# Sample tile third in the first layer, cache attention between expert slots

### What is the reference?

```python
def peer(...):                       # per row: 8 heads x 16 experts of 16384
    u = u_emb[idx]; v = v_emb[idx]   # 128 rows of 1024 floats, each
    act = gelu(einsum("td,thkd->thk", xb, u))
    return einsum("thk,thkd->td", g * act, v)
...
ckv = rmsnorm(h_kv @ w_dkv, g_ckv); kr = rope(h_kv @ w_kr)   # latent 256, rotary 32
cq = rmsnorm(h @ w_dq, g_cq); q = (cq @ w_uq)                # 512, then 16 x 96
q_lat = einsum("blhd,chd->blhc", q_nope, w_ukv[..., :64])
# prompt: causal attention over its own 512 rows, in blocks of 128
# sample: each of 8 rows over 2048 cached rows (16 pages of 128) and itself
s = (q_lat . cache_ckv + q_pe . cache_kr) * SM_SCALE
o = softmax(s) . cache_ckv;  y = (o . w_ukv[..., 64:]) @ w_o
```

### Which lines change?

The order of tiles in layer one becomes 0, 1, 4, 2, 3. The attention inputs of the sample rows stand beside tile 2's slots, before those of blocks 0 and 1, and block 2's beside tile 3's. The latent queries, the cache attention (now with two cache buffers and one of each work buffer, one sequence every 11 slots) and the first part of the merge stand between tile 3's slots; POOL issues the cache's gathers between the expert gathers. The rest of the merge, block 3's inputs, and the key and value products stand in one list after the last slot (`middle`). The work buffers of the cache lie where `w_dkv`, `w_dq` and `w_uq` had been, so these three are loaded a second time; `w_kt` is loaded during tile 3.

```diff
+        TILE_ORDER = (0, 1, 4, 2, 3, 5, 6, 7, 8, 9)
+        INPUT_ORDER = (4, 0, 1, 2, 3)
...
+        LATENT_STEPS = [("qpads", 0), ("qlat", 0), ("qlcopy", 1), ("qlturn", 2), ("qlturned", 3), ("nscore", 4),
+                        ("nscored", 5)]
+        CACHE_STEPS = [("cturn", 0, 0, 1, 1, 2, 2, 3, 3, 4), ("ccopy", 1, 1, 2, 2, 3, 3, 4, 4, 5), ("cscore", 5),
+                       ("cmax", 6), ("cexp", 7), ("cpturn", 8), ("cpcopy", 8), ("cpv", 9), ("cacc", 10)]
+        MERGE_STEPS = [("mgturn", 0), ("mgmin", 1), ("mgexp", 1), ("mgsum", 2), ("mgext", 3), ("mgsw", 4),
+                       ("mgacc", 5), ("mgoo", 6)]
+        CACHE_FIRST, CACHE_PITCH = 34, 11
 
...
-                beside[45].append(("amods", P, 1))
-                beside[138].append(("amods", NB, 2))
-                for j, m0 in enumerate((48, 75, 102, 132)):
-                    for step, *ms in ATTENTION_STEPS:
+                beside[56].append(("amods", NB, 1))
+                beside[72].append(("amods", P, 2))
+                for j, m0, steps in ((4, 57, SAMPLE_STEPS), (0, 82, ATTENTION_STEPS), (1, 103, ATTENTION_STEPS),
+                                     (2, P + 4, ATTENTION_STEPS)):
+                    for step, *ms in steps:
                         for i, m in enumerate(ms):
                             beside[m0 + m].append((step, j, i))
-                for step, *ms in SAMPLE_STEPS:
-                    for i, m in enumerate(ms):
-                        beside[138 + m].append((step, 4, i))
+                for step, m in LATENT_STEPS:
+                    beside[P + 29 + m].append((step,))
+                for b in range(NB):
+                    m0 = P + CACHE_FIRST + CACHE_PITCH * b
+                    beside[P + 29 + 4 * b if b < 2 else m0 + 10 - 2 * CACHE_PITCH].append(("cload", b))
+                    for step, *ms in CACHE_STEPS:
+                        for i, m in enumerate(ms):
+                            beside[m0 + m].append((step, b, i) if step in ("cturn", "ccopy") else (step, b))
+                for step, m in MERGE_STEPS:
+                    beside[P + 121 + m].append((step,))
 
...
+                coming = {0: (1,), 1: (4, 2), 4: (), 2: (3,), 3: ()}[t] if layer == 0 else (t + 1,) if t < 9 else ()
...
+                if t in (2, 3):
+                    for m in range(P):
+                        extra[m] += beside[P * (t - 2) + m]
                 for m in range(slots_of(t)):
                     plan += extra[m] + [("slot", t, m)]
+            if layer == 0:
+                plan += middle()
+                return plan
             plan += [("out", t0 + 4, 0), ("added", t0 + 4)]
...
+        def middle():
+            plan = [("out", 3, i) for i in range(4)] + [("added", 3)]
+            plan += [("asq", 3, 0), ("amean", 3, 0), ("aroot", 3, 0), ("anorm", 3, 0), ("anorm", 3, 1), ("mgot",),
+                     ("mgolt",), ("aturn", 3, 0), ("acopy", 3, 0), ("aturn", 3, 1), ("acopy", 3, 1), ("mgval",),
+                     ("adkv", 3, 0), ("adkv", 3, 1), ("mgov",), ("alsq", 3, 0)]
+            plan += [("adq", 3, i) for i in range(4)]
+            plan += [("alsq", 3, 1), ("mgovt",), ("mgots",), ("almean", 3, 0), ("alroot", 3, 0), ("alat", 3, 0),
+                     ("alat", 3, 1), ("alturn", 3, 0), ("alcopy", 3, 0), ("alturn", 3, 1), ("alcopy", 3, 1), ("krope",)]
+            for q in range(4):
+                plan.append(("kprod", q))
+            for q in range(4, 8):
+                plan += [("kcopy", q - 4), ("kprod", q)]
+            plan += [("kcopy", q) for q in range(4, 8)]
+            plan += [("vprod", 0), ("vcopy", 0), ("vprod", 3), ("vcopy", 3)]
+            plan += [("auq", 3, i) for i in range(6)]
+            plan += [("aqcopy", 3, 0), ("arot", 3, 0), ("arot", 3, 1), ("sproj",), ("sout",), ("ahturn", 3, 0),
+                     ("ahturn", 3, 1), ("ahcopy", 3, 0), ("vprod", 1), ("vcopy", 1), ("vprod", 2), ("vcopy", 2),
+                     ("masks",)]
             return plan
 
...
+        o = WDKV
+        CKA = o; o += ROWK
+        CKRA = o; o += ROWR
+        KRS = o; o += 512
+        PB = o; o += 512
+        PTB = o; o += 512
+        o = WUQ
+        KTS = o; o += 2 * PAST
         ACC = o; o += NB * KVL
...
+                store(2)
+                sp.wait_ge(s_pr, 2 * turn_of(2) + 2)
+                sp.dma_start(at(WKT, NH * KVL, 0, NOPE), a["w_kt"]).then_inc(s_again, 16)
                 latent_store(2)
                 queries_spill(2)
-                for m in (2, 3, 4):
-                    n_ = slot_no(4, m)
-                    sp.wait_ge(freed[n_ % RING], n_ // RING + 1)
-                mod_rows(NB, s_mm1)
-                gains(NB)
...
+            def attention_sync():
+                sp.dma_start(at(GAP, D), mod_dram[0:1, 8 * D:9 * D].partition_broadcast(P)).then_inc(s_mw, 16)
+                sp.wait_ge(s_hin, 10)
+                sp.wait_ge(s_rst[1], row_no(STORES, "peer0", 3))
+                sp.wait_ge(s_rst[0], row_no(STORES, "peer0", 2))
+                sp.dma_start(at(WV, 2 * NH * VH), a["w_v"]).then_inc(s_wglu, 16)
+                sp.wait_ge(s_tx, 10)
+                sp.dma_start(at(WK, 2 * NH * NOPE), a["w_k"]).then_inc(s_wk, 16)
+                sp.wait_ge(s_qsp, 48)
...
+            def cache_rows(b):
+                rows = at(SUB + 1, NB).bitcast(I32)
+                if b == 0:
+                    pool.wait_ge(s_pix, 1)
+                    pool.wait_ge(s_tqh, turn_of(2) + 1)
+                elif b == 1:
+                    pool.wait_ge(s_ql, 2)
+                else:
+                    pool.wait_ge(s_cpv, b - 1)
+                for dst, n_, src in ((CK[b % 2], ROWK, "cache_kv"), (CKR[b % 2], ROWR, "cache_kr")):
+                    pool.indirect_dma_start(at(dst, n_), None, a[src],
+                                            bass.IndirectOffsetOnAxis(ap=rows[:, b:b + 1], axis=0)
+                                            ).then_inc(s_ck[b % 2], 16)
...
+            def first_gathers():
+                total, k = NTILE * P + SGRP, RING
+                for ahead in range(RING):
+                    first_gather(ahead)
+                for what, *which in PLAN[0]:
+                    if what == "cload":
+                        cache_rows(*which)
+                    elif what == "krope":
+                        rotary_keys()
+                    elif what == "slot" and k < total:
+                        first_gather(k)
+                        k += 1
...
-            peer_gathers(0)
-            attention_pool()
+            first_gathers()
             blocks_pool()
```

More of the change, by code:

```diff
@@ L285, in row_no @@
             for q in passes[:passes.index(stage) + 1]:
-                for m in (4, 0, 1, 2, 3) if q == "residual" else range(5):
+                for m in {"residual": (4, 0, 1, 2, 3), "peer0": TILE_ORDER[0:5]}.get(q, range(5)):
                     if row_slot(q, m) == slot and not (passes is LOADS and (q, m) in NOT_LOADED):
@@ L431, in sums_read @@
         def sums_read(t):
-            return sum(8 if k % 5 < 4 else 1 for k in range(t + 1))
+            return sum(8 if k % 5 < 4 else 1 for k in TILE_ORDER[0:place(t) + 1])
         wq = at(WQ, KD * HQ).rearrange("p (m k n) -> p m k n", m=4, k=KD)
@@ L546, in peer_plan @@
                 plan += [("shift", t0, 0, 1), ("exps", t0, 0, 1), ("gates", t0, 0, 1)]
-            for b in range(5):
-                t = t0 + b
+            tiles = TILE_ORDER[t0:t0 + 5]
+            for b, t in enumerate(tiles):
                 extra = [[] for _ in range(slots_of(t))]
@@ L586, in peer_plan @@
                 if b:
-                    for i in range(4):
-                        extra[1 + i // 2 if t == 4 else 1 + i].append(("out", t - 1, i))
-                    extra[3 if t == 4 else 5].append(("added", t - 1))
+                    ahead = tiles[b - 1]
+                    for i in range(4 if ahead % 5 < 4 else 1):
+                        extra[1 + i // 2 if t in (3, 4) else 1 + i].append(("out", ahead, i))
+                    extra[3 if t in (3, 4) else 2 if ahead == 4 else 5].append(("added", ahead))
                     if layer:
@@ L601, in peer_plan @@
                     at_ += int(gap * 6 * heads)
[L602 to L607, removed]
+                    extra[at_].append(("shift", c, 0, heads))
+                    extra[at_ + 1].append(("exps", c, 0, heads))
@@ L608, in peer_plan @@
+                    extra[at_ + 2].append(("gates", c, 0, heads))
+                if t in (2, 3):
+                    for m in range(P):
+                        extra[m] += beside[P * (t - 2) + m]
                 for m in range(slots_of(t)):
                     plan += extra[m] + [("slot", t, m)]
+            if layer == 0:
+                plan += middle()
+                return plan
             plan += [("out", t0 + 4, 0), ("added", t0 + 4)]
-            if layer == 0:
-                for steps in beside[P + SGRP:]:
-                    plan += steps
@@ L699, in program @@
```

(160 more changed lines are left out.)

871 lines of the change are left out of this document (407 added, 464 removed).

### What did one profiled run look like?

How to read it: one execution, slowest core, us unless ns; L and a number is a source line. 1 busy time by engine, 2 the same in 40 slices (tenths; PEclk the granted TensorE clock), 3 DMA queues, 4 the chain that set the end, 5 groups by cost and what they waited for, 6 DMA issues and landing times.

```text
span 3392.3 us, 62799 instructions
## 1 busy us (share of the span) xinstructions
PE 2546.2 (75%) x25205; PEld 932.4 (27%) x25205; DVE 2292.1 (68%) x5421; ACT 1312.8 (39%) x4116; POOL 1263.0 (37%) x1131
## 2 busy tenths in 40 slices
PE   5889987777668766668878887878687687666665
PEld 3766223222003100112236462225031032001000
DVE  8734875897775786465554458766888867765645
ACT  4542333343334333344433235553343343333333
POOL 0001443444444444334411226554444434443432
PEclk8889998878768776778999998889687677667667
DMA  9778999999999999999946369999999999999997
GB/s 360 281 300 327 404 418 412 405 402 407 424 426 418 412 423 424 407 415 402 388 165 268 119 227 392 392 413 409 403 418 413 421 416 414 426 424 405 424 426 317
DMA packets 178948, 1284.32 MB, mean 379 GB/s; under 512 B 22280, under 2 KB 23408, under 8 KB 30712
## 3 DMA queue, kind: packets, MB, share of 16 engines
q0 software_dynamic: 151632, 1109.72, 79.8%
q1 hardware_dynamic: 26128, 168.87, 12.9%
q10 hardware_dynamic: 896, 1.71, 0.1%
HBM read 1268.04 MB, written 12.18 MB: 377 GB/s over the span
## 4 chain that ended last, share of the span: by engine, by line
PE 37%; DMA 35%; DVE 16%; ACT 6%; issue 3%; POOL 2%; SPq 0%; DVEq 0%; ACTq 0%; PEldq 0%; POOLq 0%
DMA arena<-peer_uv,arena 32%; PE psum L3023 12%; DVE arena L2375 8%; PE psum L2948 7%; PE psum L2907 3%; DMA arena<-b_mod 3%; PE psum L3430 2%; PE psum L2761 1%; PE psum L3181 1%; PE psum L3112 1%; POOL arena L1310 1%; DVE arena L2389 1%; ACT arena L1678 1%; DVE arena L2285 1%; ACT arena L1675 1%
## 5 line engine op out<-in xcount | busy, mean ns | idle before, releaser
L3023 PE MATMUL psum<-arena 32*32 32x512 f32 x16384 | 1471.8, 793 | 706.6 <-ACT arena L1678 650.2
L1310 POOL DMA_INDIRECT arena<-peer_uv,arena x1040 | 1157.7, 1113 | 1703.8 <-PE psum L3023 1470.7
L2375 DVE SCALAR_TENSOR_TENSOR arena<-arena 128x1024 f32<-128x1024 f32 x1040 | 1273.7, 1227 | 700.2 <-DMA arena<-peer_uv,arena 686.3
L1665 ACT ACTIVATE arena<-arena 128x1 f32<-128x1 f32 x944 | 190.8, 202 | 1387.7 <-DVE arena L2375 1386.7
L3023 PEld LDWEIGHTS psum<-arena 32*32 32x32 f32 x16384 | 215.3, 117 | 1785.5 <-ACT arena L1678 1589.2
L1678 ACT ACTIVATE arena<-arena 128x32 f32<-128x32 f32 x928 | 298.2, 321 | 30.3
L1675 ACT ACTIVATE arena<-arena 128x1 f32<-128x1 f32 x944 | 277.8, 294 | 30.7
L2948 PEld LDWEIGHTS psum<-arena 128*128 128x128 f32 x2048 | 241.5, 195 | 68.6 <-issue 66.9
L2948 PE MATMUL psum<-arena 128*128 128x128 f32 x2048 | 258.9, 282 | 1.1 <-ACT arena L1602 1.1
L2907 PE MATMUL psum<-arena 128*128 128x512 f32 x256 | 126.6, 627 | 3.0 <-DVE arena L2203 2.2
L2761 PE MATMUL psum<-arena 128*9 128x128 f32 x2048 | 83.5, 328 | 58.9 <-DMA arena<-b_mod 44.4
(11 more groups left out here) (353 smaller groups left out, 2364.2 us busy)
## 6 DMA issues: line engine op xcount, KB each, us to landing
arena<-w_mod SPq DMA_DIRECT2D x64, 1024.0 KB
arena<-peer_wq SPq DMA_DIRECT2D x16, 2048.0 KB, 12.2
arena<-peer_uv,arena POOLq DMA_INDIRECT x1040, 10.1
arena<-w_glu SPq DMA_DIRECT2D x5, 2048.0 KB, 12.9
arena<-mod_rows SPq DMA_DIRECT2D x5, 1024.0 KB
arena<-w_o SPq DMA_DIRECT2D x1, 4096.0 KB
arena<-x_after_layer SPq DMA_DIRECT2D x7, 512.0 KB
arena<-w_uq SPq DMA_DIRECT2D x1, 3072.0 KB, 13.5
```

Source lines behind the costliest of these rows:

```text
L1310: pool.indirect_dma_start(ring[r], None, a[f"peer_uv{t // 5}"], bass.IndirectOffsetOnAxis(ap=ix, axis=0)).then_inc(landed[r], 16)
L1665: act.activation(col, col, ACT.Gelu_apprx_tanh).then_inc(s_gl, 1)
L2375: dve.scalar_tensor_tensor(out=u, in0=u, scalar=GELU_IN if beside_exps(t, m) else 1.0, in1=h, op0=ALU.mult, op1=ALU.mult, accum_out=at(DOT ...
L3023: ins = pe.matmul(acc_of(t, i, c), diag[rows, r, :], ring[r][rows, D + 512 * c:D + 512 * (c + 1)], start=(m == 0), stop=last, skip_group_c ...
```

### How fast was the old version?

| | us |
|---|---|
| median of 3 runs | 3386.06 (3375.39 to 3387.4) |
| span of the profiled execution | 3392.3 |
| PE, DVE, ACT, POOL busy | 2546.2, 2292.1, 1312.8, 1263.0 |
| chain of waits | PE 37%, DMA 35%, DVE 16%, ACT 6% |

### Did it help?

The edit cost 1.0% of the run time.

| | before | after |
|---|---|---|
| median, us | 3384.89 (3375.39 to 3387.4, 4 runs) | 3420.38 (3416.57 to 3421.76, 4 runs) |
| ratio, 95% interval | | 1.0104 (1.0084 to 1.0124) |
| span of the profiled execution, us | 3392.3 | 3417.6 |
| moved, MB | 1284.32 | 1290.22 |

The account below looks back on a forecast made before the run. The prediction took DMA to set the pace while expert slots run, but not in the exposed stage. It summed 3386 - 107 + 57 + 7 = 3343 us, said 3348 for reloads, range 3312 to 3395.

Parts of the forecast that it names:

- the term of 7 us: Expert slots beside the cache attention: each slot waits behind PE's extra work of about 79 us, adding 7 us.
- 92 us of cache attention: End of layer one: the cache attention leaves the exposed stage for prompt tile 3's slots, taking 92 us off there.
- another 15 us: Exposed inputs after layer one's last prompt tile: doing the sample rows' inputs earlier removes 15 of 68 us.
- 107 were forecast: Exposed stage at the end of layer one: cache attention and sample rows' inputs together remove 107 us.
- The bytes of the cache: Tile 3's slots: 18.9 MB of cache now queue with the expert rows, where before DMA had room.
- the 57 us: Tile 3's slots: cache, second `w_dkv` and `w_dq`, and `w_kt`, 23.2 MB at 410 GB/s, add 57 us.
- the 5 us for a reload of `w_uq` and the first key weights: Exposed chain after the last slot: these reloads hold it a little, raising the forecast from 3343 to 3348 us.
- The way to a slower time that the prediction named: Cache steps stall PE, expert buffers free late: 12 us for each of eight sequences, 96 more, about 3440 us; slower 0.16.

### Why was the prediction wrong?

The prediction was 3348 us, faster by 1%; the kernel became 1% slower (3420 us). The main cause: the change shortened the exposed stage, from the last expert slot of layer one to the first of layer two, by 87.6 us, but made the slots of layer one's last tiles 115.4 us longer. About half of that (28 + 26 us) is neither bytes nor work but the places of steps in the in-order lists. With the cache steps behind the transposes moved one to four slots back, all work kept, the 88 slots between which the cache attention stands fell from 296.3 to 267.9 us and the kernel from 3420 to 3395 us. The tighter list of the blocks' inputs cost 27 us more, seen by putting the old list back in a kernel whose cache attention stood behind the last slot.

The step that failed is the term of 7 us for "in PE order each slot waits behind them", that is, for what the cache steps cost the slots beyond their bytes. It looked at PE and at sums of busy time (PE 209 of 296 us), which did fit. Of PE's cache matmuls only the transposes waited, 4.3 us for cache rows; some of their weight loads, which overlap matmuls, waited 19 us for the copies. The waits fell on DVE, 106 us for PE in its two copies of the cache steps, 18 with the steps later, and less on ACT, 44 and 15. Each copy of a PE result in DVE's list holds up the multiplies behind it until PE has come that far, and the lead that the six buffers give is lost. The term measured 28 us, fourfold.

The other points:

- That 92 us of cache attention leave the exposed stage was right. That another 15 us go with the sample rows' inputs was not: the stage lost 87.6 us where 107 were forecast. Without the cache attention it was 53 + 37 us up to the exposed block, and is 44 + 51 us now, 5 longer. Two things in the step lists can explain it, though no run takes them apart: the sample rows' steps had stood beside block 3's, which are a chain of the same kind, and block 3's steps had begun four slots ahead of the last one, where they now begin behind it. The granted clock of the first of these parts was 0.97 before and is 0.66 now.
- The bytes of the cache were sized rightly. 18.9 MB at 410 GB/s are 46 us, and with the steps later the 88 slots stood at a DMA share of 1.01 and 419 GB/s, 267.9 us, 45 above what 88 slots take at 2.53 us each, the pace of tile 2 before. The 92 us hidden thus cost some 45 us back, as the slots had no free DMA time. The rest of the 57 us, `w_kt` and the second `w_dkv` and `w_dq`, was not measured by itself. Nor was the 5 us for a reload of `w_uq` and the first key weights that hold the exposed chain; in the changed kernel PE waited there 3.0 us for `w_v` and never for these.
- The way to a slower time that the prediction named was that the cache steps stall PE in its order, so that buffers come free late, for 96 us. Buffers did come free late, but the engine that stalled was DVE, and it cost 28 us. A slower kernel had been given a chance of 0.16.
- The inputs' new list, 24 slots long in place of 30, was in the diff and in no term. It put the rotation into the slot of the copy that it waits for, and with the old list back the 80 slots of the inputs took 27 us less.

The sum after the fact, from the slots of the two traces: -87.6 exposed, +45 bytes of the cache, +28 order of its steps, +26 spacing of the inputs, +16 for the sample rows' inputs and what stands beside them, and -2 elsewhere, 25 us in all. The +16 was not taken apart. The two order losses were removed in separate kernels, never in one: the 88 cache slots leave no room in the list for the old spacing. So that the kernel would then beat the one before is an inference.

Leaving out bytes alone (14.2 MB) took 10.6 us off the cache slots, leaving out seven of eight sequences' transposes and copies alone 3.7, both together 23.1. None of the three touched the copy of the turned probabilities, which stood in the slot of its transpose and held DVE for 6 to 7 us in each sequence. Moving it, with the others, brought the transfers back to their pace; how much of the 28 us belongs to which step, and how much to the higher granted clock that came with the move (0.79 to 0.85), stays open.

The Trainium skill ("Perfetto Trace Analysis", section "Optimization Strategy") says that where the most-contended engine changes over time, interleaving the regimes may help, and that a gap that repeats on the engine that should be full can mean too few buffers. The trace agrees with the first only as far as the exposed stage goes, 87.6 us shorter. For the second, this case had another reason: with the same six buffers, later places for the steps took the intervals of over 5 us between two multiplies from 23 to 9 in 88 slots, and the DMA share from 0.95 to 1.01.

### What carries over to other kernels?

Moving exposed work into a stretch that transfers already fill saves its time less the time of its bytes (here 92 us less some 45); count these first. In an in-order list a step that reads another engine's result must stand far enough behind it that the reader would be idle there anyway, or it takes away the lead that the buffers give, though every sum of busy time fits. When leaving out either of two suspects changes little, neither is cleared: leave out both, and then move the steps without leaving anything out.

### What did the runs show of the hardware?

The granted clock differed between stretches that do the same expert slots. In the 88 slots with no cache work it was 0.70, with PE busy 143 of 227 us; with the cache work and the waits 0.79 (209 of 296 us); with the same work and its steps later 0.85 (188 of 267 us). PE's busy time has to be read beside it. The last of these stretches holds all but one sequence's value products (some 2 us), so nearly the same matmuls took some 19 us less of PE's time. The value products show it most (mean ns is the second number behind the bar), first in the changed kernel, 1525 to 1821 us, then with the steps later, 1535 to 1802 us:

```profile
L3438 PE MATMUL psum<-arena 128*32 128x256 f32 x256 | 26.1, 579 | 0.0
```

```profile
L3438 PE MATMUL psum<-arena 128*32 128x256 f32 x224 | 13.5, 382 | 0.0
```

In the exposed stage of the kernel before, at a granted clock of 0.94, they also took 382 ns.

Gathers of cache rows, most of them in descriptors of 16 KB, and of expert rows, 8 KB, together ran at 419 GB/s, the pace of expert rows alone before (tile 2, 1005 to 1329 us: 419 GB/s).
